# Turn order of token blocks at each weight in the second stage of a gated-conv and pooling encoder layer, and a unit-by-unit release of two later weights

## The diff under test

In a unit of the second stage, the groups are keyed so that all blocks of the half use the first weight, then all the second, and so on, where before a block went through all four weights before the next block began. The last unit of the second half keeps the old order. Tanh, gate and add are keyed with their groups. The pieces of w_o and w_pgate that belong to units 2 to 7 of the first half now also wait for the second group of the first block in the unit before; those of units 0 and 1 are as before.

```diff
@@ -787,9 +787,12 @@
         p2_last = [None]
 
         def p2_unit(j, k, ws, key, gate_m):
+
             N = k.N
+            others = [kb for kb in halves[k.half].blocks if kb is not k] if (k.half, j) != (1, 7) else []
             hv = hT[k.half]
-            g8 = 8 * mm_us(N)
+            g8 = 8 * mm_us(N) + sum(8 * mm_us(kb.N) for kb in others)
+            key = key + sum(8 * mm_us(kb.N) * (1 if others else 4) for kb in halves[k.half].blocks[:k.b])
             bks = [bank() for _ in range(4)]
...
-            ke = key + g8
+            ke = key + 8 * mm_us(N)
             tt = []
             for g in range(2):
                 t = Buf([p_A if g == 0 else p_B], "t")
@@ -1010,12 +1013,13 @@
...
+        p2_done = []
         for j in range(8):
             kj = T_P2[0] + j * 2 * 4 * 8 * MM
             w_last = load_p2(0, j, kj - 30.0, [p_w])
             for name, dst, src, kk in rl[2 * j:2 * j + 2]:
                 OP('pool', lambda e, d, dst=dst, src=src, kk=kk: d(e.dma_start(out=dst[:, kk, :], in_=src[kk * 128:(kk + 1) * 128, :])), 0.57, kj - 5.0,
-                   outs=[res(f"{name}{kk}")], dma=0.524, sem=f"ld_{name}{kk}", after=norm_done, tag=f'{name}{kk}')
+                   outs=[res(f"{name}{kk}")], dma=0.524, sem=f"ld_{name}{kk}", after=norm_done + (p2_done[-1:] if j > 1 else []), tag=f'{name}{kk}')
...
             for k in H1.blocks:
-                p2_unit(j, k, wins[(0, 2, j)], kj + k.b * 4 * 8 * MM, all_p1 if j == 0 else ())
+                p2_unit(j, k, wins[(0, 2, j)], kj, all_p1 if j == 0 else ())
+            p2_done.append(H1.blocks[0].p2h[-1])
...
             for k in H2.blocks:
-                p2_unit(j, k, wins[(1, 2, j)], kj + k.b * 4 * 8 * MM, ())
+                p2_unit(j, k, wins[(1, 2, j)], kj, ())
```

## The computation

```python
h = _rmsnorm(x, g_pre)
xa, ba, ca, za, xb, zb, ga, gb = jnp.split(h @ w_in, 8, axis=-1)
# branch A: short gated causal conv          -> v = (ba * conv) * silu(za)
# branch B: trailing means minus token, mixed -> q = mixed * silu(zb)
ya = v @ w_a_out
yb = q @ w_b_out
m = sigmoid(ga) * ya + sigmoid(gb) * yb      # the second stage of the kernel
o = m @ w_o
x1 = x + _rmsnorm(o, g_post)
out = x1 + (p @ w_ple) * sigmoid(x1 @ w_pgate)   # o, x1, out: the third stage
```

## Where the time went without the edit

| | before |
|---|---|
| time, median of 3 runs | 759.58 us (759.38 to 759.58) |
| the profiled execution's own time | 759.77 us |
| its span on the slowest core (all cores) | 758.2 us (756.5 to 758.2) |
| granted TensorE clock, mean by core | 0.998 to 1.000 |
| PE busy | 745.3 us (98%) |
| DVE / ACT / POOL busy | 384.3 / 254.3 / 339.8 us |
| PE's share of the chain that ended last | 93% |

### Its profile

How to read it: one execution, slowest core, us unless ns; L and a number is a source line. 1 busy time by engine, 2 the same in 40 slices (tenths; PEclk the granted TensorE clock), 3 DMA queues, 4 the chain that set the end, 5 groups by cost and what they waited for, 6 DMA issues and landing times.

```text
span 758.2 us, 13217 instructions; the slowest of 8 cores (756.5 to 758.2 us)
## 1 busy us (share of the span) xinstructions
PE 745.3 (98%) x4386; PEld 376.5 (50%) x4386; DVE 384.3 (51%) x639; ACT 254.3 (34%) x514; POOL 339.8 (45%) x514
## 2 busy tenths in 40 slices
PE   6899999999999999999999999999999999999998
PEld 5665454444444444454545545455455555555444
DVE  4775667776622112455557666575751212224655
ACT  3533444442211111333333333343421111115453
POOL 5333555558642433342435536466582342211544
PEclk9999999999999999999999999999999999999999
DMA  8999769858995564827547384474747354306643
GB/s 184 219 149 195 92 156 167 155 109 130 172 156 78 75 92 61 139 76 138 87 85 129 78 135 79 90 132 63 152 84 119 56 80 63 55 0 202 157 119 125
DMA packets 65907, 87.82 MB, mean 116 GB/s; under 512 B 30897, under 2 KB 34737, under 8 KB 65842
## 3 DMA queue, kind: packets, MB, share of 16 engines
q0 software_dynamic: 29792, 50.41, 45.1%
q1 hardware_dynamic: 36050, 36.57, 17.4%
HBM read 117.35 MB, written 11.36 MB: 170 GB/s over the span
## 4 chain that ended last, share of the span: by engine, by line
PE 93%; DMA 4%; POOL 1%; DVE 1%; issue 1%; ACT 0%; SPq 0%; DVEq 0%; ACTq 0%; POOLq 0%
PE ps L604 74%; PE ps L829 8%; PE ps L876 7%; DMA w<-w_in 2%; PE ps L882 2%; DMA wo<-x 2%; PE ps L745 1%; PE ps L575 0%; PE ps L781 0%; POOL sp L713 0%; POOL mT L595 0%; DVE hb L562 0%; DVE sg L894 0%; ACT hb L555 0%; DVE qT L897 0%
## 5 line engine op out<-in xcount | busy, mean ns | idle before, releaser
L604 PE MATMUL ps<-hB,w 128*128 128x512 bf16 (+1 forms) x912 | 156.5, 326 | 0.0
L604 PE MATMUL ps<-hA,w 128*128 128x512 bf16 (+1 forms) x816 | 143.6, 329 | 2.6 <-DVE hA L579 1.9
L604 PEld LDWEIGHTS ps<-hB,w 128*128 128x128 bf16 x912 | 77.1, 98 | 72.0
L604 PE MATMUL ps<-hB,hA 128*128 128x512 bf16 (+1 forms) x624 | 108.6, 326 | 0.0
L604 PEld LDWEIGHTS ps<-hA,w 128*128 128x128 bf16 x816 | 69.2, 98 | 69.0 <-issue 3.7
L808 DVE SCALAR_TENSOR_TENSOR tA<-tA,ps 128x512 f32<-128x512 f32 (+1 forms) x40 | 24.3, 609 | 141.5 <-PE ps L604 141.5
L604 PE MATMUL ps<-hA,mT 128*128 128x512 bf16 x400 | 91.4, 379 | 0.0
L811 POOL TENSOR_TENSOR mT<-tA,tB 128x512 bf16<-128x512 f32 (+1 forms) x40 | 44.0, 1109 | 84.4 <-DVE tB L808 84.0
L604 PEld LDWEIGHTS ps<-hB,hA 128*128 128x128 bf16 x624 | 52.8, 98 | 49.1
L805 ACT ACTIVATE tA<-ps 128x512 f32<-128x512 f32 (+1 forms) x40 | 21.3, 533 | 152.3 <-PE ps L604 147.5
L876 PE MATMUL ps<-wpg,x1T 128*128 128x512 bf16 (+2 forms) x296 | 61.7, 362 | 0.0
(11 more groups left out here) (131 smaller groups left out, 903.0 us busy)
## 6 DMA issues: line engine op xcount, KB each, us to landing
w<-w_in POOLq DMA_DIRECT2D x75, 256.0 KB, 7.3
hA<-w_in POOLq DMA_DIRECT2D x26, 256.0 KB, 8.0
hA<-x SPq DMA_DIRECT2D x10, 512.0 KB, 3.5
y<-hA SPq DMA_DIRECT2D x10, 512.0 KB, 3.8
mT<-w_in POOLq DMA_DIRECT2D x19, 256.0 KB, 8.7
wo<-x SPq DMA_DIRECT2D x9, 512.0 KB, 8.2
wpg<-x SPq DMA_DIRECT2D x8, 512.0 KB, 13.9
w<-w_b_out POOLq DMA_DIRECT2D x14, 256.0 KB, 5.5
```

Source lines behind the costliest of these rows:

```text
L604: ins_ = e.matmul(bk.ap[:, parts[0]:parts[1]], lhsT=w.ap[:, kk, :], rhs=act(kk), start=(kk == 0), stop=(kk == 7))
```

## Expected

The prediction took TensorE to bound the kernel where the change acts. Its sum was 759.58 - 0.74 = 758.84 us, given as 758.9 because the wait may come back in part, with a range of 757.9 to 760.3.

## Measured

The edit hardly moved the run time (+0.42%).

The changed kernel takes 762.96 us, the median of its six runs, against 759.58 us before: a ratio of 1.0042 with a 95% interval of 1.0029 to 1.0056. It is slower by 3.4 us. One run of either kernel fell into a slower state of the chip (916.38 us, at a granted clock of 0.815 to 0.83 on four cores, and 898.32 us), and the ratio, like all medians and ratios of the experiments, leaves such runs out.

The account below looks back on a forecast made before the run.

Parts of the forecast that it names:

- a wait of 0.74 us: Head of the first half's second stage: one group waits 0.74 us for a weight's DMA; the change could remove it.
- bound by its own matmuls: Both second stages: TensorE busy in all of the window, 98.30 of 98.30 us and 124.80 of 124.80 us.
- The strongest rival: Second half: three temporaries short, one add of 1109 ns in seven units, 7.8 us, about 766.7 us; slower in all 0.09.
- the idle time at the end: Last window, behind the third stage: 3.54 us idle (13.60 less 10.06), taken as not touched by the change.

## Looking back

### Why the prediction was wrong

It said 758.9 us, from 759.58 less a wait of 0.74 us, and gave a slower kernel 9 chances in 100. The kernel took 762.96 us.

**The main cause of the slower time.** GpSimd's DRAIN, its closing instruction at the end of the program, took 10.28 us instead of 4.98, on all cores, and ended at 761.2 us of the span, 3.8 us after SyncE had seen the last store land (757.4 us). Before, it ended at 756.5 us and was hidden behind the last store (758.0 us). With GpSimd's last two adds moved to VectorE, so that the same DRAIN starts 4.0 us sooner, the changed kernel took 759.67 us against 759.99 for the kernel before on that chip: the loss is gone.

**Which part of the change does it.** The unit-by-unit release of w_o and w_pgate: alone it gave 763.58 against 759.99 us and a DRAIN of 10.36 us. The turn order alone gave a DRAIN of 4.97 us and a time that can't be told from before (ratio 1.0010, interval 0.9999 to 1.0022).

**How.** The length of DRAIN went with two things, the number of transfers and a pause of GpSimd. Sixteen more small transfers late in the kernel before lengthened DRAIN from 4.98 to 6.28 us, 0.082 us each. The same sixteen in the changed kernel shortened it from 10.28 to 6.28 us, and the time went back to that of the kernel before (ratio 1.0001). The 5.31 us between the two lengths are worth about 65 transfers by that rate, an estimate.

The pause goes with the shorter length, on all eight cores. In the kernel before, its 197th of 206 transfers starts after 1.88 us in which it waits for nothing that the profile shows, and with the turn order alone the 197th is late as well, by 1.95 us against the changed kernel. In the changed kernel and with the release alone, the two with the long DRAIN, it is not, nor is a later one. With sixteen more transfers in the changed kernel the pause comes at the 218th of 222, which starts 1.57 us behind the gate that it waits for, against 0.11 us in every other kernel. So the pause and the shorter DRAIN went together with the release, and came back together with more transfers. What GpSimd does in the pause and in DRAIN is in no trace. What starts a pause, and why it is missing with pieces released one unit at a time where the same pieces issued early had it, stays open.

Of the closing DRAINs GpSimd's alone changed its length; SyncE's, with 93 transfers in each of these kernels, took 7 to 13 ns.

**What held.** TensorE was bound by its own matmuls in the stage (busy for 97.77 of 98.30 us and 124.01 of 124.80 us in the changed kernel, with some records missing), and the wait for a weight went away. No core shows it with the turn order alone or with the release alone. That either half removes it is not shown so: in the kernel before with sixteen more transfers only one core of eight had it (1.02 us). The fall of the DMA share at the head of the stage belongs to the release (0.51 with it alone, 1.09 with the turn order alone, 1.08 before). What the wait was worth was not resolved: three of eight cores had it in the kernel before, and the turn order alone, without the wait and with the short DRAIN, did not get faster. The strongest rival, three temporaries of each kind being short for three blocks, did not come: TensorE has no wait in the second half's second stage on any core, and the third stage started no later. The price that the prediction gave it, one add of 1109 ns a unit, was low: that is a mean of wide and narrow blocks, and an add of 512 columns takes 1.27 us.

**The step that failed.** The prediction took the idle time at the end, 3.54 us from TensorE's last matmul to the end of the span, for something that the change does not touch, because no computation there changes. In the changed kernel that stretch took 7.4 us (754.0 to 761.4). In these traces the span ends 0.2 us after the later of two things, SyncE's DRAIN behind the last store (758.0 us before) and GpSimd's DRAIN (761.2 us after), and the change lengthened the second by 5.31 us, when it had ended only 1.6 us ahead of the first. That margin, and a DRAIN of 5 us close to the path, were readable from the trace of the kernel before. That DRAIN would grow was not.

### What to carry to other kernels

When the chain of waits ends some microseconds before the span does, look at the instructions of the program's end, engine by engine, before taking that stretch as fixed. If GpSimd issues many transfers, as here 206, look whether its last work ends well ahead of the last store: here its closing DRAIN ended 8.99 us after its last add with or without the last two, and these two moved to VectorE took over 3 us off the changed kernel. A change in when transfers are issued was here paid for hundreds of microseconds later, without a single wait of TensorE from 210 to 755 us on any core: the pieces were held back at 216 to 286 us, and the cost came at 757.

### What the runs showed of the hardware

- GpSimd's DRAIN at the end of the program took 4.97 to 10.92 us in seven kernels. From the end of GpSimd's last add it took 3.68 us (kernel before, turn order alone), 4.99 (either kernel with sixteen more transfers), 8.99 (changed kernel, with or without the last adds moved) and 9.07 (release alone), within 3 ns on the eight cores of each. Each of sixteen transfers added to the kernel before cost 0.082 us.
- The closing DRAINs of the other engines did not change in any of these kernels: 7 to 13 ns on SyncE, 0.29 us on ScalarE, 0.30 us on VectorE, 1.30 us on TensorE's queue.
- Adding sixteen transfers made the changed kernel faster, from a ratio of 1.0042 to one of 1.0001 against the kernel before, each on its own chip.
- The granted clock of 0.88 in the last window after (744.6 to 763.0 us) is no cause: TensorE's last matmul ended at 754.0 us, and the clock was 1.00 from 744.6 to 754 us.
